# Two bisections in flight, four homes for rectified products, and earlier targets for a bisection's steps

### What is the reference?

```python
def dsa_attend(k, v, k_idx, pos_k, rel_bias, n_top, q, q_idx, w_idx, pos_q):
    dots = jnp.einsum('bthd,bsd->bths', q_idx, k_idx).astype(jnp.float32) * (IDX_DIM ** -0.5)
    score = jnp.einsum('bths,bth->bts', jax.nn.relu(dots), w_idx.astype(jnp.float32))
    score = jnp.where(chunk_admissible(pos_q, pos_k)[None], score, -jnp.inf)
    _, sel = lax.top_k(score, n_top)
    ...

def reference(...):
    (q_lat, q_pe, ckv, kpe, gate_a, q_b, k_b, v_b, q_idx, k_idx, w_idx, gate_b) = project(xp, pos_p, *lw)
    o_lat = sweep(functools.partial(mla_attend, ckv, kpe, pos_p), (q_lat, q_pe), pos_p)
    o_b = sweep(functools.partial(dsa_attend, k_b, v_b, k_idx, pos_p, rel_bias, n_top_p),
                (q_b, q_idx, w_idx), pos_p)
    xp = combine(xp, o_lat, o_b, gate_a, gate_b, mla_w_uv[l], w_out[l])
```

### What does the change do?

The small state of a bisection (`bis`, `wid`, `bst`) gets two homes, taken by the tile's parity; a search waits for the mask of the tile two before instead of one before. `rr` gets four homes instead of two. The targets of a tile's bisection are spread from half a stage before the stage to 0.4 of it, instead of over 0.97 of it, so that its steps have lower targets than what is ready beside them. The scratch set aside for dynamic DMA is made 1024, which makes room. `search(i)` is called in the same way in each function that takes part in a bisection.

```diff
@@ -21,6 +21,7 @@
 PE_RATE = 2100.0
 STAGE = 1.25
 NBLK = 33
+NRR = 4
 class Tally:
@@ -70,7 +71,7 @@
 def build_once(known):
-    nc = bass.Bass("TRN2", target_bir_lowering=False)
+    nc = bass.Bass("TRN2", target_bir_lowering=False, dynamic_dma_scratch_size=1024)
     st = ExitStack()
     tl = Tally(nc, st, known)
     sig, at = tl.sig, tl.at
@@ -155,14 +156,14 @@
     wabs = sb("wabs", [128, 8], F32)
     wsgn = sb("wsgn", [128, 8], F32)
     stt = sb("stt", [128, 8], F32)
-    bst = sb("bst", [128, 9, 6], F32)
-    wid = sb("wid", [128, 2, NITER], F32)
+    bst_r = [sb("bst%d" % j, [128, 9, 6], F32) for j in range(2)]
+    wid_r = [sb("wid%d" % j, [128, 2, NITER], F32) for j in range(2)]
     two = sb("two", [128, 2, NITER], F32)
-    bis = sb("bis", [128, 12], F32)
+    bis_r = [sb("bis%d" % j, [128, 12], F32) for j in range(2)]
     rc = sb("rc", [128, 16], F32)
     sc = sb("sc", [128, 4128], F32)
     mb = sb("mb", [128, 4128], BF16)
-    rr = [sb("rr%d" % j, [128, 512], F32) for j in range(2)]
+    rr = [sb("rr%d" % j, [128, 512], F32) for j in range(NRR)]
     Pt = [sb("P%d" % j, [128, 512], BF16) for j in range(3)]
@@ -204,6 +205,11 @@
         return dict(qbT=qbT_r[i % 3][:], sga=sga_r[i % 3][:], sgb=sgb_r[i % 3][:], sc=sc_r[i % 2], mb=mb_r[i % 2],
                     qlatT=qlatT_r[i % 2][:], qpeT=qpeT_r[i % 2][:],
                     cos=cos_p[:, i, :], sin=sin_p[:, i, :], o=o_p, r0=i * 128, x=xp[i * 128:(i + 1) * 128, :])
+
+    def search(i):
+
+        j = 1 if i == S else i % 2
+        return bis_r[j], wid_r[j], bst_r[j]
     def before(i):
@@ -465,8 +471,8 @@
             elif k == "R":
                 out.append(("PE", ("D",) + key))
                 C("ACT", "g3", i)
-                if rr_no[key] >= 2:
-                    out.append(("DVE", ("A",) + rr_at[rr_no[key] - 2]))
+                if rr_no[key] >= NRR:
+                    out.append(("DVE", ("A",) + rr_at[rr_no[key] - NRR]))
             else:
                 out.append(("ACT", ("R",) + key))
                 C("DVE", "g3", i)
@@ -477,7 +483,7 @@
             i = s_[1]
             if en == "POOL":
                 return [("DVE", s_)]
-            return [("DVE", ("A",) + last_idx[i])] + ([("DVE", ("mask", i - 1))] if i != S and i >= 3 else [])
+            return [("DVE", ("A",) + last_idx[i])] + ([("DVE", ("mask", i - 2))] if i != S and i >= 4 else [])
         if k == "bw":
             return [("POOL", ("bb", s_[1]))]
         if k == "bc":
@@ -724,7 +730,7 @@
         spread(target, f, t + dur, *m)
         place_comb(target, j, t, f, t + dur if m else f + 12.0)
         if j + 1 < NT:
-            place_bisect(target, j + 1, t, t + 0.97 * dur)
+            place_bisect(target, j + 1, t - 0.5 * dur, t + 0.4 * dur)
         if j + 2 < NT:
             place_proj(target, j + 2, t, t + dur, j + 3 if j + 3 < NT else None)
         t += dur
@@ -1315,10 +1321,10 @@
                     ve.wait_ge(*at("pv", unit_no[last_unit_of[(S, "s")]]))
                 else:
                     ve.wait_ge(*at("mb", i - 2))
-            e.tensor_scalar(out=dst, in0=rr[no % 2][:, 0:n], scalar1=wsgn[:, 0:1], scalar2=None, op0=ALU.mult).then_inc(sig("dve_idx", "sc_", key), 1)
+            e.tensor_scalar(out=dst, in0=rr[no % NRR][:, 0:n], scalar1=wsgn[:, 0:1], scalar2=None, op0=ALU.mult).then_inc(sig("dve_idx", "sc_", key), 1)
         else:
             ve.wait_ge(*at("sc_", (i, c, h - 1)))
-            e.scalar_tensor_tensor(out=dst, in0=rr[no % 2][:, 0:n], scalar=wsgn[:, h:h + 1], in1=dst, op0=ALU.mult,
+            e.scalar_tensor_tensor(out=dst, in0=rr[no % NRR][:, 0:n], scalar=wsgn[:, h:h + 1], in1=dst, op0=ALU.mult,
                                    op1=ALU.add).then_inc(sig("dve_idx", "sc_", key), 1)
         if i != S and key == last_idx[i]:
             ve.wait_ge(*at("sc_", key))
@@ -1340,13 +1346,14 @@
         return n, math.sqrt((n - ku) / ku) * 1.001 + 1e-3, math.sqrt((TOPK - 1) / (n - TOPK + 1)) * 1.001 + 1e-3
     def dve_bracket(ve, i):
+        bis, wid, bst = search(i)
         e, t = ve.e, T(i)
         ve.wait_ge(*at("sc", i))
         if i != S:
-            ve.wait_ge(*at("mb", S if i == 2 else i - 1))
+            ve.wait_ge(*at("mb", S if i <= 3 else i - 2))
         n = bracket(i)[0]
         pieces = (n + 511) // 512
         size = [n * (q + 1) // pieces // 2 * 2 - n * q // pieces // 2 * 2 for q in range(pieces)]
@@ -1629,11 +1640,12 @@
         no = rr_no[key]
         ac.wait_ge(*at("ps_idx", key))
         ac.wait_ge(*at("wabs", i))
-        if no >= 2:
-            ac.wait_ge(*at("sc_", rr_at[no - 2]))
-        e.activation(out=rr[no % 2][:, 0:n], in_=w_bank("dot", key)[:, 0:n], func=AF.Relu, scale=wabs[:, h:h + 1]).then_inc(sig("act_idx", "rr", key), 1)
+        if no >= NRR:
+            ac.wait_ge(*at("sc_", rr_at[no - NRR]))
+        e.activation(out=rr[no % NRR][:, 0:n], in_=w_bank("dot", key)[:, 0:n], func=AF.Relu, scale=wabs[:, h:h + 1]).then_inc(sig("act_idx", "rr", key), 1)
     def act_sign(ac, it, i):
+        bis, wid, bst = search(i)
         e, t = ac.e, T(i)
         n, m, nd = bis_split(i)
         if i != S:
...
```

### Where does the old version spend its time?

How to read it: one execution, slowest core, us unless ns; L and a number is a source line. 1 busy time by engine, 2 the same in 40 slices (tenths; PEclk the granted TensorE clock), 3 DMA queues, 4 the chain that set the end, 5 groups by cost and what they waited for, 6 DMA issues and landing times.

```text
span 1391.2 us, 27776 instructions; the slowest of 8 cores (1386.1 to 1391.2 us)
## 1 busy us (share of the span) xinstructions
PE 997.0 (72%) x7908; PEld 533.4 (38%) x7908; DVE 914.3 (66%) x2200; ACT 980.1 (70%) x1720; POOL 314.4 (23%) x768
## 2 busy tenths in 40 slices
PE   3056640299989977777877878887878787977766
PEld 3032220167765534343434443433334343433332
DVE  1555577633335777877777887878776787777541
ACT  2045757555555767776878888798979999898864
POOL 2373210055421133222122211211121111120100
PEclk9577555599999988998999999999989999999988
DMA  8743110187712111011011010101010101000000
GB/s 222 253 116 93 44 50 0 50 271 198 198 57 75 54 53 54 19 38 51 16 39 49 9 52 1 54 4 51 1 53 2 46 9 46 8 16 1 16 1 16
DMA packets 61716, 83.10 MB, mean 60 GB/s; under 512 B 19200, under 2 KB 39424, under 8 KB 61568
## 3 DMA queue, kind: packets, MB, share of 16 engines
q1 hardware_dynamic: 61568, 81.33, 19.5%
HBM read 68.15 MB, written 13.09 MB: 58 GB/s over the span
## 4 chain that ended last, share of the span: by engine, by line
PE 45%; ACT 17%; issue 16%; DVE 13%; DMA 4%; POOL 2%; SPq 2%; DVEq 1%; ACTq 0%; POOLq 0%
PE psx L780 7%; ACT sb_mb L1647 6%; ACT sb_P L1655 5%; PE psx L874 4%; PE psx L976 4%; ACT sb_rr L1634 3%; PE psx L978 3%; DVE sb_sc L1321 3%; PE psx L1030 3%; PE psx L1023 3%; PE psx L895 2%; DMA sb_cf<-w_in 2%; PE psx L966 2%; PE psx L967 2%; PE psx L1001 2%
## 5 line engine op out<-in xcount | busy, mean ns | idle before, releaser
L1655 ACT ACTIVATE sb_P<-psx 128x512 bf16<-128x512 f32 x676 | 402.0, 604 | 145.3 <-PE psx L952 57.5
L1379 DVE TENSOR_SCALAR_CACHE_REDUCE sb_mb<-sb_sc,sb_bis 128x1664 bf16<-128x1664 f32 (+13 forms) x159 | 243.7, 1533 | 90.5 <-POOL sb_bis L1767 87.1
L1634 ACT ACTIVATE sb_rr<-psx,sb_wabs 128x512 f32<-128x512 f32 (+4 forms) x376 | 240.7, 645 | 50.9 <-DVE sb_sc L1321 24.3
L1321 DVE SCALAR_TENSOR_TENSOR sb_sc<-sb_rr,sb_wsgn,sb_sc 128x512 f32<-128x512 f32 (+4 forms) x329 | 229.2, 697 | 56.9 <-ACT sb_rr L1634 46.9
L1647 ACT ACTIVATE sb_mb<-sb_sc,sb_bis 128x2464 bf16<-128x2464 f32 (+14 forms) x145 | 209.5, 1445 | 38.6 <-DVE sb_bis L1397 30.3
L780 PE MATMUL psx<-sb_w_in_b,sb_hT 128*128 128x512 bf16 (+2 forms) x800 | 180.9, 373 | 15.8 <-ACT sb_hT L1543 3.5
L895 PE MATMUL psx<-sb_KT,sb_qiT 128*128 128x512 bf16 (+3 forms) x304 | 110.5, 365 | 49.9 <-ACT sb_rr L1634 39.0
L1023 PE MATMUL psx<-sb_KA_ckv,sb_P 128*128 128x129 bf16 x1088 | 107.1, 223 | 44.6 <-ACT sb_P L1655 40.9
L1023 PEld LDWEIGHTS psx<-sb_KA_ckv,sb_P 128*128 128x128 bf16 x1088 | 75.3, 99 | 115.8 <-issue 96.1
L1761 POOL TENSOR_TENSOR sb_bis<-sb_bis,sb_wid 128x1 f32<-128x1 f32 x126 | 47.5, 377 | 306.8 <-DVE sb_bis L1397 306.7
L976 PE MATMUL psx<-sb_qbT,sb_KT 128*128 128x512 bf16 x272 | 109.3, 402 | 7.0 <-DVE sb_mb L1406 5.7
(11 more groups left out here) (236 smaller groups left out, 1835.9 us busy)
## 6 DMA issues: line engine op xcount, KB each, us to landing
sb_xb<-xp SPq DMA_DIRECT2D x32, 512.0 KB, 4.9
y_p<-sb_xb SPq DMA_DIRECT2D x16, 512.0 KB, 2.7
sb_sc<-w_in SPq DMA_DIRECT2D x12, 512.0 KB, 7.6
sb_cf<-c_kidx SPq DMA_DIRECT2D x32, 128.0 KB, 2.5
sb_cf<-c_ckv SPq DMA_DIRECT2D x16, 256.0 KB, 3.6
sb_cf<-c_k SPq DMA_DIRECT2D x16, 256.0 KB, 4.0
sb_cf<-c_v SPq DMA_DIRECT2D x16, 256.0 KB, 5.0
sb_sc<-c_ckv SPq DMA_DIRECT2D x16, 256.0 KB, 3.1
```

The lines of the kernel that those rows point to most:

```text
L1321: e.scalar_tensor_tensor(out=dst, in0=rr[no % 2][:, 0:n], scalar=wsgn[:, h:h + 1], in1=dst, op0=ALU.mult, op1=ALU.add).then_inc(sig("dve_i ...
L1379: e.tensor_scalar(out=t["mb"][:, 0:nd], in0=t["sc"][:, 0:nd], scalar1=bis[:, 0:1], scalar2=None, op0=ALU.is_ge, op1=ALU.add, accum_out=bis ...
L1634: e.activation(out=rr[no % 2][:, 0:n], in_=w_bank("dot", key)[:, 0:n], func=AF.Relu, scale=wabs[:, h:h + 1]).then_inc(sig("act_idx", "rr", ...
L1655: e.activation(out=Pt[no % 3][0:f["nk"], :], in_=bank(no % 2)[0:f["nk"], :], func=AF.Exp).then_inc(sig("act_att", "P", no), 1)
```

### How fast was the old version?

| what | us |
|---|---|
| median of 3 runs | 1394.11 (1391.12 to 1395.1) |
| the profiled execution's own time | 1392.77 |
| its span, slowest core | 1391.2 |
| busy: TensorE, ScalarE, VectorE, GpSimd | 997.0, 980.1, 914.3, 314.4 |
| exponentials of both attentions (ScalarE) | 402.0 in 676 |
| rectified products (ScalarE) | 240.7 in 376 |
| counts of the bisections, VectorE | 243.7 in 159 |
| counts of the bisections, ScalarE | 209.5 in 145 |

### What was predicted before the run?

It took the chain of serial bisections as the limit, then ScalarE and the couplings of exponentials and TensorE. With terms of 30, 2 to 5 and perhaps 5 us, it took 1394 - 32 = 1362 us, between 1335 and 1392.

### What happened to the run time?

The kernel now needs 3.2% less time.

| | before | with the change |
|---|---|---|
| median of the timed runs, us | 1394.61 | 1348.64 |
| ratio to before, 95% interval | | 0.9676 [0.9651, 0.9702] |
| span of the profiled execution, us | 1391.2 | 1348.3 |
| spans of its eight cores, us | 1386.1 to 1391.2 | 1330.9 to 1348.3 |

The change takes 3.2%, some 45 us. (In some executions the cores of one die show a lower clock and take longer; ratios leave these out, so a median of all runs can differ from its ratio, and where one was profiled, for the kernel with both sets of homes and the old targets, its rows are of core 5, on the other die.)

A forecast was written before the change was run, and what follows sets the result against it.

The forecast's parts named there:

- Searches run nearly end to end and set the pace: From first to last searched tile, the chain of one bisection, nineteen steps of about 70 us, sets the pace; no engine full.
- The change breaks that chain in two, worth 30 us through a fuller ScalarE: From 500 to 1300 us, a search may begin while the one before runs; 800 us shrink by about 4%, 30 us.
- ScalarE's share rises by about 3 points from some 82%: From 500 to 1300 us, ScalarE's mean busy share, 76.6% early and 87.0% late, rises by about 3 points.
- Four homes for products add 2 to 5 us: Four homes for rectified products let ScalarE run ahead of the sums, worth 2 to 5 us more.
- Early targets put a search's steps in front: In the searched tiles, early targets put a bisection's steps in front; no size of its own was given.
- The last 91 us give 5 us: At the end, where ScalarE is busy for only 54.9 us, an earlier last mask saves perhaps 5 us.
- Load and stream stay as they are: The load and stream phases, up to about 490 us, do not change.
- The way to end slower, counts in front that hold up exponentials: Counts of about 2 us on ScalarE and VectorE delay exponentials, VectorE blocks more often: about 1405 us; slower 0.14.
- The sum: The whole forecast: 32 us taken off 1394 us, giving 1362 us.

### Why was the prediction right, and where it was wrong?

The prediction said 1362 us, between 1335 and 1392, faster with a chance of 0.79; the kernel takes 1348.6 us, and the ratio to before is 0.9676 [0.9651, 0.9702].

**The main cause.** From 490 to 1345 us the kernel before had two limits that took turns, and each hid the other. In tiles 3 to 11 a tile's scores were complete 5 to 20 us before the mask of the tile before (tile 8: 760.4 us, its search started at 773.9 us), and the search had to wait for the one home of a search's state. In tiles 12 to 15 the scores came 3 to 11 us after that mask. What held scores up was the couple of rectifier and weighted sum with two homes for its products: TensorE, ScalarE and VectorE waited 89.4 us at it, 32.0 us of them in tiles 12 to 15. With the search homes alone the kernel took 0.9973 of before: its searches overlapped up to tile 7, it was 12.5 us ahead at tile 8, and from there on the scores came last, in all tiles but one. With the product homes alone it took 0.9870: scores were early, but the searches of tiles 3 to 12 stood behind a mask, and it gained only after tile 11. With both, at the old targets, it took 0.9605. The two parts alone add up to 1.6%, together they give 4.0%. All of the gain and more is from the pair, and most of it exists only together: one part moves the time to the other's limit.

**How it comes.** The homes do not work by letting an engine pass a wait. With the order of every engine as before and only the homes added, the kernel took 0.9950 of before. The other 3.5% of the 4.0% need the new order, which the planner can only write when it may count on the homes. A plan can also turn out better or worse by chance, and no run isolates that; the two pairs of kernels that differ in the targets alone lie 0.3% and 0.7% apart, well below the 2.4% that the pair gives beyond its parts.

Point by point:

- *Searches run nearly end to end and set the pace.* Right for tiles 3 to 11. For tiles 12 to 15 it failed: the row it was read from, the sum of GpSimd's waits (112.3 us in 13), holds both kinds of gap, 1 to 7 us each behind a mask and 10 to 21 us each behind late scores, and the four late ones are 62.2 us of it. The prediction put the whole down to the mask, the last step and the statistics. The position of the last sum of each tile would have told them apart.
- *The change breaks that chain in two, worth 30 us through a fuller ScalarE.* The mechanism is seen: in tiles 3 to 8 of the changed kernel a search starts 4 to 15 us before the mask of the tile before, and by tile 8 the kernel is 36.6 us ahead. What failed is that the search homes do this by themselves. Alone they were worth 0.3%; with the product homes already there they were worth 37 us (1377.2 to 1340.0 us, at the old targets).
- *ScalarE's share rises by about 3 points from some 82%.* Right: from the mask of tile 2 to that of tile 15 it went from 82.6% to 85.7%, and by that alone 832.6 us shrink by 30 us. The stretch became 46.7 us shorter, because ScalarE's busy time in it fell as well, by 14.1 us, where the prediction had said that work is neither added nor taken away. This is the size that was missed. About 5 of the 14 us moved behind the last mask and 2 ahead of the mask of tile 2; the other 7 us are a fall of the engine's whole busy time, from 980.1 to 973.1 us, whose cause is open.
- *Four homes for products add 2 to 5 us.* The term that was mis-sized most: alone they gave 1.3%, about 18 us, and they are what makes the search homes usable. From the trace before, TensorE's 38.7 us, VectorE's 32.4 us and ScalarE's 18.3 us of waits at the products were there to be counted.
- *Early targets put a search's steps in front.* They bring nothing. Alone they took 1.0033 [1.0019, 1.0047] of before, and the order of the engines didn't change before about 1100 us. With both sets of homes the new targets gave 0.9676 [0.9651, 0.9702] where the old ones gave 0.9605 [0.9568, 0.9643]. The loss is at the end: from the mask of tile 14 to the end the changed kernel takes 127.6 to 130.0 us on its eight cores, the kernel with both sets of homes and the old targets 118.1 to 121.9 us on cores 4 to 7. On core 5 the last mask comes at 1295.5 us instead of 1292.4 us, and 51.5 us remain behind it instead of 48.2, with 44 instructions of ScalarE instead of 40. Up to there the new targets lose nothing: on core 5 the masks of tiles 11 to 13 are within 1 us of each other (tile 13: 1143.9 and 1144.4 us).
- *The last 91 us give 5 us.* Wrong in sign. From the last mask to the end it took 45.7 us and now 51.5 us; 40 exponentials are left for it instead of 32.
- *Load and stream stay as they are.* Right: the mask of tile 2 is at 510.9 us instead of 512.9 us.
- *The way to end slower, counts in front that hold up exponentials.* It has a grain of truth in the exponentials left over at the end, but VectorE's waits for a new threshold fell, from 87.1 to 75.6 us, instead of rising.
- *The sum.* The terms of the prediction, 30, 2 to 5 and 5 us, add up to 37 to 40 us and not to the 32 us that it took off; by them the forecast would have been 1354 to 1357 us.

That the time fell in the range is in part luck. The product homes were put far too low, the end had the wrong sign, the sum was too small, and ScalarE needed less busy time than was thought; these errors went against each other in part. What was right and carried it is one observation: no engine was full while a chain of waits was.

What stays open: what sets the pace now. ScalarE is 93.4% busy between 1100 and 1200 us, but a search of tiles 12 to 15 still takes 62 to 68 us from its first count to its mask, against 63 to 70 us before. The new order with the old homes was not run either.

### What carries over to other kernels?

When a kernel's order is planned ahead, look for each stage at what comes last, its input or the release of its buffer, and do so at the early and the late stages separately: a wait that dominates the sum may belong to half of them. Two constraints that take turns must be loosened together, and a trial of one alone says little about its worth (0.3% and 1.3% here, 4.0% together). A buffer that the planned order doesn't count on was worth next to nothing here (0.5%), so loosen the plan and the waits in one step, and try a change of priorities apart from a change of buffers: here the priorities seem to cost 0.7% of what the buffers win. Compare stretches that hold the same work, from one mask to another, and not the same microseconds.

### What did the runs show of the hardware?

The mean duration of ScalarE's instructions rose though none was changed: the exponentials from 604 to 622 ns, the rectified products from 645 to 677 ns, while the engine's busy time fell from 980.1 to 973.1 us. Page of the kernel after, busiest groups of ScalarE (busy and mean ns of one behind the bar):

```profile
L1667 ACT ACTIVATE sb_P<-psx 128x512 bf16<-128x512 f32 x676 | 416.9, 622 | 114.4 <-PE psx L958 58.0
...
L1645 ACT ACTIVATE sb_rr<-psx,sb_wabs 128x512 f32<-128x512 f32 (+4 forms) x376 | 251.0, 677 | 30.3 <-PE psx L910 16.1
```

The records overlap: in the trace of before an exponential starts at 1240.32 us and lasts 0.63 us, and the next instruction of ScalarE starts at 1240.80 us. The rise is all in such records. An exponential that began when the record before it had ended took 597 ns in both kernels; one that began while the record before it still ran took 609 ns before (388 of 676) and 638 ns after (417 of 676). So in a fuller engine more records lie over a neighbour, and a sum of means overstates what it does. Why the overlapping ones became longer is not shown. The Trainium skill, in "Perfetto Trace Analysis", section "Optimizing Scalar/DVE Operations", says that a profiled latency holds more than the time the engine is busy, since the write's acknowledgement overlaps with the next instruction. By that statement neighbouring records lie over each other, and these rows agree in kind.

In the profiled executions the eight cores ran within 5 us of each other before (1386.1 to 1391.2 us) and within 17 us after (1330.9 to 1348.3 us); in the other three executions of the changed kernel they were within 7 to 10 us. Why they spread was not looked into.
